# Routed gates applied to a block's output instead of in the sum; gathers that add into the destination; input products ahead of the gate products

**Profiler page.** How to read it: one execution, slowest core, us unless ns; L and a number is a source line. 1 busy time by engine, 2 the same in 40 slices (tenths; PEclk the granted TensorE clock), 3 DMA queues, 4 the chain that set the end, 5 groups by cost and what they waited for, 6 DMA issues and landing times.

```text
span 2467.5 us, 30860 instructions
## 1 busy us (share of the span) xinstructions
PE 2277.8 (92%) x9070; PEld 1538.9 (62%) x9071; DVE 1627.5 (66%) x2598; ACT 939.8 (38%) x1457; POOL 394.9 (16%) x421
## 2 busy tenths in 40 slices
PE   7988999989999999998888999999999999995897
PEld 4534444446666666765446778888888878874343
DVE  7699999883324344332466777676756687776995
ACT  2211121212223233332114776665656576662110
POOL 0000244430000000000001111111111111112662
PEclk9988999986658899797888999999999999998899
DMA  4200000031122220231425988787877698886782
GB/s 179 86 0 34 34 35 34 0 149 61 42 86 86 86 86 1 86 116 47 161 95 209 340 322 319 264 313 278 322 251 273 246 385 297 324 322 265 262 277 97
DMA packets 92382, 423.91 MB, mean 172 GB/s; under 512 B 17424, under 2 KB 18576, under 8 KB 66832
## 3 DMA queue, kind: packets, MB, share of 16 engines
q1 hardware_dynamic: 53856, 301.24, 33.4%
q0 software_dynamic: 23472, 67.14, 8.5%
q10 hardware_dynamic: 14976, 54.53, 5.4%
HBM read 374.10 MB, written 100.66 MB: 192 GB/s over the span
## 4 chain that ended last, share of the span: by engine, by line
PE 70%; DVE 19%; DMA 4%; issue 4%; ACT 2%; POOL 1%; POOLq 0%; SPq 0%; ACTq 0%; DVEq 0%
PE logit L1190 20%; PE logit L1202 10%; PE acc L970 8%; PE logit L1028 7%; PE acc L1044 5%; DVE at L1392 5%; PE logit L1139 5%; DVE at L1391 5%; PE turn L946 4%; DVE acc L1730 4%; PE turn L1091 3%; DMA y_slots<-at 2%; PE logit L1060 2%; PE logit L1005 2%; PE logit L1031 1%
## 5 line engine op out<-in xcount | busy, mean ns | idle before, releaser
L970 PE MATMUL acc<-at,at 128*128 128x512 f32 (+1 forms) x1024 | 411.8, 558 | 0.0
L1548 DVE TENSOR_TENSOR lo_up<-raw_up,hi_up 128x1024 fp32r<-128x1024 f32 x256 | 296.5, 1221 | 95.8 <-ACT hi_up L788 95.6
L970 PEld LDWEIGHTS acc<-at,at 128*128 128x128 f32 x1024 | 184.3, 193 | 202.2 <-issue 202.0
L788 ACT ACTIVATE hi_up<-raw_up 128x1024 fp32r<-128x1024 f32 x256 | 249.9, 1048 | 52.0 <-DMA raw_up<-in_w_exp_up 25.7
L1190 PE MATMUL logit<-hi_up,xT_hi 128*128 128x512 f32 x768 | 204.0, 408 | 23.9 <-issue 23.1
L1190 PE MATMUL logit<-hi_up,xT_lo 128*128 128x512 f32 x768 | 195.4, 397 | 0.0
L1028 PE MATMUL logit<-at,at 64*128 64x512 f32 (+7 forms) x384 | 192.0, 619 | 0.7 <-ACT at L739 0.7
L1190 PE MATMUL logit<-lo_up,xT_hi 128*128 128x512 f32 x768 | 191.4, 392 | 0.0
L663 POOL COPY at<-idx_all 128x1 uint32 (+1 forms) x99 | 44.8, 453 | 832.4 <-PE turn L1091 720.3
L1391 DVE MAX8 at<-at 128x8 f32<-128x384 f32 (+5 forms) x192 | 171.9, 895 | 6.6
L1190 PEld LDWEIGHTS logit<-hi_up,xT_hi 128*128 128x128 f32 x768 | 139.2, 191 | 55.5 <-issue 29.3
(11 more groups left out here) (222 smaller groups left out, 3487.4 us busy)
## 6 DMA issues: line engine op xcount, KB each, us to landing
raw_up<-in_w_exp_gate SPq DMA_DIRECT2D x64, 1024.0 KB, 8.9
raw_up<-in_w_exp_up SPq DMA_DIRECT2D x64, 1024.0 KB, 11.1
raw_dn<-in_w_exp_down SPq DMA_DIRECT2D x64, 1024.0 KB, 7.9
y_slots<-at ACTq DMA_DIRECT2D x104, 512.0 KB
at<-in_w_in SPq DMA_DIRECT2D x7, 2048.0 KB, 7.8
at<-in_x SPq DMA_DIRECT2D x8, 512.0 KB, 8.2
h_emb<-at SPq DMA_DIRECT2D x8, 512.0 KB, 2.6
at<-in_w_o SPq DMA_DIRECT2D x1, 4096.0 KB, 12.9
```

The source lines that it names most:

```text
L788: act.activation(hi[:, h], raw_w[:, h], ACT.Copy).then_inc(hi_rdy, 1)
L970: m = pe.matmul(pa[u % 2][:, 0:n], hT[:, k, t * P:(t + 1) * P], w_sl[g % 2][:, k, 0:n], start=(k == 0), stop=(k == KC - 1))
L1548: dve.tensor_tensor(lo[:, h], raw_w[:, h], hi[:, h], ALU.subtract).then_inc(done, 1)
```

**Old kernel.**

| what | us |
|---|---|
| time, median of 3 runs (lowest, highest) | 2478.32 (2470.39, 2485.09) |
| the profiled execution's own time | 2469.18 |
| its span | 2467.5 |
| PE busy in the span | 2277.8 (92%) |
| DVE busy | 1627.5 (66%) |
| ACT busy | 939.8 (38%) |
| POOL busy | 394.9 (16%) |
| last store of block rows in flight from 2257.91, for | 2.66 |
| mean granted clock of TensorE, share of full speed | 0.917 |

**Task.**

```python
def moe(h, ...):
    scores = sigmoid(xt @ w_router)
    ...                                   # group-limited choice of 8 experts: eidx
    gate = take_along_axis(scores, eidx)
    gate = gate / sum(gate) * ROUTED_SCALE
    ...
    y = (silu(xb @ w_gate[e]) * (xb @ w_up[e]) @ w_down[e]) * wts[:, None]
    acc = acc.at[toks].add(y)
    ...
    return routed + shared

ffn = moe(h, ...)
h = layer_norm(DEEPNORM_ALPHA * h + ffn, ln2_g, ln2_b)
gate = sigmoid(h @ w_ple_gate + b_ple_gate)
h = h + gate * (p @ w_ple_proj)
```

**Patch.** A row of `h_mix` becomes 64 elements longer, and the token's 64 gates stand behind its 1024 values. The row gather of a block brings them along; GpSimd copies the column of the block's expert into `gate_column`, and ScalarE uses it as the scale when it reads the block's output from PSUM. The table of gates by slot is no longer made. In the final stage all eight tiles have an `acc` of their own, which first gets ALPHA times the row plus the shared part; the eight gathers of a tile then add into it in the DMA, each after the one before it has landed, in waves of three, three and two tiles. The input products of all tiles come first and go to SBUF. The last addition moves from GpSimd to VectorE. Cut to its core:

```diff
+RW = D + NE
...
     h_d = nc.dram_tensor("h_emb", (S, D), F32).ap()
-    h1_d = nc.dram_tensor("h_mix", (S, D), F32).ap()
...
         hidTh, hidTl = at(40448, 2, P, dt=F32R, name="hidT_hi"), at(36864, 2, P, dt=F32R, name="hidT_lo")
         xTh, xTl = at(38400, KC, P, dt=F32R, name="xT_hi"), at(42768, KC, P, dt=F32R, name="xT_lo")
-        xg = [at(o, D, name="rows") for o in (37376, 44304)]
...
         xT = at(38400, KC, P, name="xT")
...
-        xg_v = [v.rearrange("p (q k) -> p k q", k=KC) for v in xg]
+        xs_v = xs.rearrange("p (q k) -> p k q", k=KC)
+        xg_v = [v[:, 0:D].rearrange("p (q k) -> p k q", k=KC) for v in xg]
+        gcol = at(39560, IDXC, name="gate_column")
         hid_v = hid.rearrange("p (q j) -> p j q", j=2)
         wpg, wpp = at(12288, KC, D, name="w_gate_out"), at(20480, 2, D, name="w_in_out")
         g2, b2, bp = at(47184, D), at(48208, D), at(49232, D)
 
-        acc = [at(o, D, name="acc") for o in (0, 1024, 29696)]
-        ysh = [at(o, D, name="ysh") for o in (2048, 3072, 30720)]
-        yk = [at(4096 + 1024 * i, D, name="yk") for i in range(8)]
-        h2T = at(24576, KC, P)
-        zt, ot = at(25600, D), [at(26624 + 1024 * i, D) for i in range(2)]
-        pt_sb = [at(28672 + 256 * i, PLE) for i in range(3)]
-        ppT = at(29440, 2, P)
...
-                    sp.dma_start(h1_d[t * P:(t + 1) * P, :], h1).then_inc(h1_st, 16)
+                    sp.dma_start(h1_d[t * P:(t + 1) * P, 0:D], h1).then_inc(h1_st, 16)
...
                 shared_rows(b)
+                if b == 5:
+                    sp.wait_ge(gate_rdy, 1)
+                    sp.dma_start(h1_d[:, D:RW].rearrange("(t q) e -> q t e", q=P), gate).then_inc(gate_st, 16)
...
-            sp.wait_ge(down_done, n_routed + SHB)
-            sp.wait_ge(y_st, n_routed * 16 + SHB * 16)
-
-            for t in range(NT + 2):
-                if t < NT:
-                    if t >= 3:
-                        sp.wait_ge(o_rdy, t - 2)
-                    ts = slice(t * P, (t + 1) * P)
-                    for dst, src in ((acc[t % 3], h1_d[ts, :]), (ysh[t % 3], y_d[ts, :]), (pt_sb[t % 3], p_t[t])):
-                        sp.dma_start(dst, src).then_inc(row_in[t % 3], 16)
+            for t in range(3):
+                sp.dma_start(pt_sb[t], p_t[t]).then_inc(pt_in[t], 16)
+            sp.wait_ge(dn_free, NE)
+            sp.wait_ge(y_st, SHB * 16)
+            for t in range(NT):
+                ts = slice(t * P, (t + 1) * P)
                 if t >= 2:
-                    sp.wait_ge(o_rdy, t - 1)
-                    sp.dma_start(out_t[t - 2], ot[t % 2]).then_inc(o_st[t % 2], 16)
+                    sp.wait_ge(a_rdy, t - 1)
+                for dst, src in ((acc[t], h1_d[ts, 0:D]), (ysh[t % 2], y_d[ts, :])):
+                    sp.dma_start(dst, src).then_inc(row_in[t % 2], 16)
+            for t in range(3, NT):
+                sp.wait_ge(t_rdy, n_routed * 2 + (T_ALL + 2) + t - 2)
+                sp.dma_start(pt_sb[t % 3], p_t[t]).then_inc(pt_in[t % 3], 16)
+            for t in range(NT):
+                sp.wait_ge(o_rdy, t + 1)
+                sp.dma_start(out_t[t], ot[t % 2]).then_inc(o_st[t % 2], 16)
             for i in range(2):
...
             gather(0, idx_all[:, 1:2], 2)
+            pool.wait_ge(x_got[1], 16)
+            pool.tensor_copy(gcol[:, 2:3], xg[1][:, D:D + 1]).then_inc(gcol_rdy, 1)
+            pool.wait_ge(gcol_rdy, 2)
             pool.wait_ge(t_rdy, T_ALL + 2)
             gather(1, idx_all[:, 2:3], 3)
             n_routed = pool.value_load(bend_i[0:1, NE:NE + 1], min_val=NE, max_val=MAXB - SHB)
 
+            def own_gates(i, gathered, r):
+
+                pool.wait_ge(x_got[i], gathered)
+                e1 = pool.value_load(tab[0:1, bass.ds(r + (SHB + 1), 1)], min_val=1, max_val=NE)
+                pool.tensor_copy(gcol[:, bass.ds(r + 3, 1)], xg[i][:, bass.ds(e1 + (D - 1), 1)]).then_inc(gcol_rdy, 1)
+
             def rows_ahead(r):
 
                 odd = pool.value_load(parity[0:1, bass.ds(r, 1)], min_val=0, max_val=1)
                 column = idx_all[:, bass.ds(r + 3, 1)]
-                pool.wait_ge(t_rdy, r * 2 + (T_ALL + 4))
-                pool.sem_inc(go, 1)
                 with pool.If(odd < 1):
+                    own_gates(0, r * 8 + 16, r)
+                    pool.wait_ge(gcol_rdy, r + 3)
+                    pool.wait_ge(t_rdy, r * 2 + (T_ALL + 4))
+                    pool.sem_inc(go, 1)
                     gather(0, column, r + 4)
                 with pool.Else():
+                    own_gates(1, r * 8 + 24, r)
+                    pool.wait_ge(gcol_rdy, r + 3)
+                    pool.wait_ge(t_rdy, r * 2 + (T_ALL + 4))
+                    pool.sem_inc(go, 1)
                     gather(1, column, r + 4)
 
...
 
-            def gather_y(t, ks):
-                for k in ks:
-                    if t:
-                        pool.wait_ge(y_used, 8 * (t - 1) + k + 1)
-                    pool.indirect_dma_start(out=yk[k], out_offset=None, in_=y_d,
-                                            in_offset=bass.IndirectOffsetOnAxis(ap=slot8i[:, t, k:k + 1], axis=0)
-                                            ).then_inc(y_in[k], 16)
-
...
-            def residual(t):
-                pool.wait_ge(m_rdy, t + 1)
-                pool.tensor_tensor(ot[t % 2], ot[t % 2], acc[t % 3], ALU.add).then_inc(o_rdy, 1)
-
-            gather_y(0, range(TOPK))
-            for t in range(NT):
-                if t + 1 < NT:
-                    gather_y(t + 1, range(4))
-                if t >= 2:
-                    residual(t - 2)
+            def add_y(t, k):
+
+                if k == 0:
+                    pool.wait_ge(a_rdy, t + 1)
+                else:
+                    pool.wait_ge(y_sum[t], 16 * k)
+                pool.indirect_dma_start(out=acc[t], out_offset=None, in_=y_d,
+                                        in_offset=bass.IndirectOffsetOnAxis(ap=slot8i[:, t, k:k + 1], axis=0),
+                                        compute_op=ALU.add).then_inc(y_sum[t], 16)
+
+            def rstd2(t):
                 rsqrt(2 * NT + t + 1, (vareps[:, 0, :], var_rdy), rs[:, 0, :], rstd_rdy)
-                if t + 1 < NT:
-                    gather_y(t + 1, range(4, TOPK))
-            residual(NT - 2)
-            residual(NT - 1)
+
+            WAVES = [(0, 1, 2), (3, 4, 5), (6, 7)]
+            for w, tiles in enumerate(WAVES):
+                for k in range(TOPK):
+                    for t in tiles:
+                        add_y(t, k)
+                    if w and k in (1, 4, 7):
+                        rstd2(WAVES[w - 1][k // 3])
+            for t in WAVES[-1]:
+                rstd2(t)
...
                 act.wait_ge(down_done, g + 1)
                 act.wait_ge(y_st, g * 16)
-                act.activation(y_sb, lg[1][:, :], ACT.Copy).then_inc(y_out, 1)
+                act.wait_ge(gcol_rdy, g - (SHB - 2))
+                act.activation(y_sb, lg[1][:, :], ACT.Copy, scale=gcol[:, bass.ds(g - (SHB - 2), 1)]).then_inc(y_out, 1)
...
+            for t in range(NT):
+                turn_out2(ppT)
+                act.wait_ge(p_mm, t + 1)
+                for c in range(2):
+                    act.activation(pp[:, t, c * 512:(c + 1) * 512], pa[c][:, :], ACT.Copy).then_inc(pp_rdy, 1)
+
             def gate_of(t):
                 act.wait_ge(z_rdy, t + 1)
                 act.activation(zt, zt, ACT.Sigmoid).then_inc(s_rdy, 1)
 
             for t in range(NT):
                 if t:
-                    act.wait_ge(p_mm, t)
-                turn_out2(ppT)
+                    act.wait_ge(g_mm, t)
                 turn_out2(h2T[:, 0:4, :])
                 turn_out2(h2T[:, 4:8, :])
...
+                pe.wait_ge(pt_in[t % 3], 16 * (t // 3 + 1))
+                turn2([pt_sb[t % 3][:, j * P:(j + 1) * P] for j in range(2)])
+                pe.wait_ge(t_out, base + tu[0])
+                if t:
+                    pe.wait_ge(pp_rdy, 2 * t)
+                for c in range(2):
+                    for k in range(2):
+                        m = pe.matmul(pa[c][:, :], ppT[:, k, :], wpp[:, k, c * 512:(c + 1) * 512],
+                                      start=(k == 0), stop=(k == 1))
+                m.then_inc(p_mm, 1)
...
-                for c in range(2):
-                    for k in range(2):
-                        m = pe.matmul(pa[c][:, :], ppT[:, k, :], wpp[:, k, c * 512:(c + 1) * 512],
-                                      start=(k == 0), stop=(k == 1))
-                m.then_inc(p_mm, 1)
 
...
+                dve.tensor_tensor(gate, gate, bc(den8, (NT, NE), 2), ALU.mult).then_inc(gate_rdy, 1)
 
...
             hidden_split(n_routed - 1)
-            gates_by_slot()
...
                     dve.wait_ge(o_st[t % 2], 16 * (t // 2))
-                dve.wait_ge(p_mm, t + 1)
-                for c in range(2):
-                    h = slice(512 * c, 512 * (c + 1))
```

(87 more changed lines are left out.)

**Estimate beforehand.** VectorE bound the final stage before; then chained adding gathers: 2262 + 185 = 2447 us, plus 46.5 us of gate products and about 8 us, span 2501 us; 11 us offset gives about 2512, leaned to 2508 us. Range 2443 to 2542 us.

**Effect.** The kernel now needs 2.4% more time.

| | before | after |
|---|---|---|
| time, median, us | 2480.0 | 2540.1 |
| lowest to highest | 2470.39 to 2485.09 | 2528.73 to 2542.39 |
| ratio, 95% interval | | 1.0238 [1.0194, 1.0282] |
| span of the profiled execution, us | 2467.5 | 2527.0 |
| first gather of the final stage starts | 2262.4 | 2268.5 |

The kernel became slower by 60 us. The span grew by 59.5 us: the first gather starts 6.1 us later, the stretch from the first to the last gather grew from 155.7 to 194.2 us (+38.5), and what follows the last gather grew by 14.9 us.

The account below looks back on a forecast made before the run.

Parts of the forecast that it names:

- Bound by VectorE before, relieved by the change: Behind the last routed block: VectorE binds the kernel before, TensorE almost as busy; the sums leaving it free about 82 us.
- Nothing in the expert loop: Inside the expert loop: one column copy a block on a mostly idle engine and rows 256 bytes longer, given 0 us.
- An adding gather takes at most twice the queues, 2.9 us: Final gathers: reading the destination too doubles about 1.5 us of all queues for 512 KB to 2.9 us at most.
- 6.5 us for a round of the last wave, and so 180 us for the gathers: Final stage: eight rounds in each wave, 8 us for waves of three, 6.5 us for the last of two, 180 us together.
- the start: Start of the final stage: 5 us added for the other loads there.
- Three tiles' gate products behind the last sum: End of the kernel: three tiles wait for TensorE, 14.0 us each plus turns, 46.5 us, then about 8 us to the end.
- The last corrections: From span to time: 11 us added to 2501 us gives about 2512 us, then a lean to shorter rounds gives 2508 us.
- The strongest way to the other side: Final gathers: addition costs queues nothing, rounds about 5.2 us, sums land at 2387 us, time 2453 us; faster by over 0.5%: 0.28.

**Why the prediction missed the size.**

**The cause.** The kernel became 60 us slower (2480.0 to 2540.1 us) because the eight gathers of a tile add in the DMA. Such a gather kept the DMA queues busy for 2.88 us where a plain one of the same 512 KB took 1.53 us, and it delays the next gather of its tile, which the kernel lets start only once it has landed. With the addition alone taken out of the changed kernel (the gathers overwrite, the waits stay) the time fell to 2484.6 us in one run. With the sum back on VectorE, and all else as changed, it was 2480.6 us, 1.0022 [0.9997, 1.0047] of the kernel before. In the waves of three the queues bind: over a quiet stretch a gather started each 2.50 us, and with all eight tiles' gathers in flight at once still only each 2.47 us, at 211 GB/s and a DMA share of 1.06. In the waves of two the chain of landings binds: with four such waves and little else running a gather started each 3.3 us, at 160 GB/s, and its landing took 6.1 to 6.5 us of a round of 6.6.

The Trainium skill, "Collectives: The Full Stack", section "The bandwidth ceiling: the fold count and why AG ≠ RS ≠ AR", says of transfers between ranks that a ReduceScatter, which adds, is slower than an AllGather, which copies, because the add needs two source reads on the same ring and not because adding costs cycles, and puts its rate at half. The ratio of 1.88 here, of gathers into one core, agrees with that; that the second read is the reason is the page's, the traces show only the ratio.

**Bound by VectorE before, relieved by the change: right, and worth little.** The forecast called TensorE busy for "almost as long" as VectorE in the final stage; its row has TensorE at 19.28 us of 20 and VectorE at 18.90, so TensorE was no less full. What speaks for VectorE is the chain of waits of the kernel before, of which its sums are the largest part (30.9% from 2180 us on). VectorE lost 100 us of work. With the sum back on VectorE but without gate factors, a tile took it 20.56 us in place of 21.8, yet the time did not fall. The likely reason, read from the chain of waits and not tried: the input products put first hold the first gate product until 40 us after the first gather (31 us before the change). The forecast had taken the moved input products as free; in the changed kernel they are, as nothing else is ready then.

**Nothing in the expert loop: right within what is seen.** With only the adding undone, the longer rows, the copied gate column and the scale in the block's read all stay, and the time is that of the kernel before within half a per cent. A cost or gain below that, some 12 us, would not show.

**An adding gather takes at most twice the queues, 2.9 us: right** (2.88 us by the time of its packets; 2.47 us from start to start when nothing else ran). The forecast worked out 8.8 us for a round of three from it and then took 8 us without a row for the difference; 8.4 and 8.5 us were measured.

**The step that failed: 6.5 us for a round of the last wave, and so 180 us for the gathers.** The last wave took 65.6 us, 8.2 us a round, where the forecast had 52 us. The figure itself was good for a quiet machine: with all waves made of two tiles, quiet rounds took 6.6 us and waves beside norms, gate products and output stores 6.8 to 7.5 us a round. The forecast priced the last wave as if it ran alone. That is 13.5 us of the miss. Three output stores were issued during the last wave of the changed kernel, and where one was in flight most gathers took 7.1 to 9.2 us to land, against 6.3 to 6.7 us without; the kernel with waves of two shows the same pattern. So the stores are the likely part of the company that costs, but no run moved them, and why a round took 8.2 us here and at most 7.5 us there stays open. The waves of three add 7 us (135 us for 128) and the start 1 us (6.1 for 5), so the last sum lands at 2469.1 us in place of 2447.

**Three tiles' gate products behind the last sum: right.** 57.9 us were measured from there to the end, 54 forecast; the first of them took 16.85 us in place of 14.0. The reason given was right too: GpSimd issued the inverse deviation of the first of these tiles 13.8 us after VectorE had its variance ready, behind the last gathers, and TensorE stood idle for 9.44 us before that tile. What an earlier place in GpSimd's order would bring was not tried. The span was forecast as 2501 us and came out as 2527.0.

**The last corrections went the wrong way.** The 4 us taken off for shorter rounds had no row behind them, and the timed median lies 13 us above the profiled span, not 11. That offset is chance: an execution's own time is 1.7 us above its span in both kernels, and the profiled execution was the fastest of four in the changed kernel (2528.7 us, the others 2540.1 to 2542.4). So 26 us of sizes, 4 us of leaning and 2 us of offset make the 32 us between 2508 and 2540.1 us. The direction was right; the forecast rise of about 30 us was half of the measured one.

**The strongest way to the other side did not come.** Had the addition cost the queues nothing, 2453 us had been forecast. With the addition taken out the time was 2484.6 us: rounds took 5.9 to 6.3 us, not 5.2, and 66.3 us stayed behind the last gather. So even free additions would have left this arrangement about level with the kernel before. What VectorE gave back is used up by the waves: three tiles' sums end together, so TensorE got its first gate products 67.4 us after the first gather (30.6 us before the change), and from the third tile on it went through them without another wait for a sum until 8 us before the end.

**What to carry to other kernels.**

Before moving a sum from a busy engine into the DMA, multiply the share that the plain transfers take by about 1.9, the ratio measured here (0.59 became 0.90 over a longer stretch), and see whether the queues have that time. No run here had room enough to show a gain. Where each adding transfer waits for the landing of the one before on its destination, as here, also count landings in series, with the stores of the same stretch beside them. Ask when the engine behind the sums gets its first tile: sums that advance together also end together. And work put ahead into a gap is free only as long as nothing behind it becomes ready during that time.

**What the runs showed of the hardware.**

- An adding gather of 128 rows of 4 KB kept all queues busy for 2.66 to 3.08 us by the time of its packets, a plain one for 1.53 to 1.63 us. Adding gathers alone started one each 2.47 us with eight in flight (211 GB/s) and each 3.3 us with two (160 GB/s).
- GpSimd needed 1.55 us to issue an adding gather and 0.94 us for a plain one of the same kernel, so the issue too is 0.6 us dearer.
- The DMA share in the profile read above 1 (1.04 to 1.07) while the queues were full of adding gathers. It read 0.94 at 160 GB/s with two of them in flight, so a high share did not mean that no more could be moved.
- In TensorE's idle stretch of the changed kernel (2333 to 2355 us) the granted clock was 0.50, the lower level of 1.2 GHz, and 0.77 on the mean of the next 20 us. There a tile's gate products took 16.1 to 16.85 us after a pause of 5.65 us or more and 14.0 us after one of 1.05 us or less.
